# Two chained transformer blocks on one core: three input projections compute their gate columns earlier, the exponential's table is loaded beside the last chunk, row squares are taken by halves, and an embedding's first sums move to VectorE

**Trace summary.** One profiled execution on the slowest core, in us unless ns is written; L12 is line 12 of the kernel. 1 busy time (PEld: TensorE's weight loads), 2 busy tenths in 40 slices (PEclk: granted clock), 3 DMA queues, 4 the chain that ended last, 5 costly groups with the idle time before them and its releaser, 6 DMA issues.

```text
span 1592.5 us, 24799 instructions
## 1 busy us (share of the span) xinstructions
PE 1525.2 (96%) x9192; PEld 1300.7 (82%) x9192; DVE 896.7 (56%) x2039; ACT 663.5 (42%) x1352; POOL 574.1 (36%) x335
## 2 busy tenths in 40 slices
PE   5999999999999999999999999987999999999998
PEld 3788978998998878888988788965788778877787
DVE  4575787666665365933742789056321499817312
ACT  3322355444554353335642423456423432346332
POOL 1233235900001553547615344422344444430244
PEclk9999999999999999999999999999999999999999
DMA  9421213331013333331003332300123223210322
GB/s 326 118 65 55 75 54 94 94 101 34 28 41 120 106 106 93 93 93 41 28 14 96 91 95 84 89 27 28 54 80 102 80 93 105 93 53 2 96 90 93
DMA packets 102630, 128.60 MB, mean 81 GB/s; under 512 B 10544, under 2 KB 60656, under 8 KB 102512
## 3 DMA queue, kind: packets, MB, share of 16 engines
q1 hardware_dynamic: 102512, 127.01, 25.8%
HBM read 124.90 MB, written 2.10 MB: 80 GB/s over the span
## 4 chain that ended last, share of the span: by engine, by line
PE 84%; DVE 7%; ACT 3%; issue 3%; POOL 1%; DMA 1%; SPq 1%; DVEq 0%; ACTq 0%; POOLq 0%
PE psum L973 19%; PE psum L975 19%; PE psum L974 19%; PE psum L1203 8%; PE psum L1191 4%; PE psum L943 3%; PE psum L1120 2%; PE psum L1165 1%; PE psum L1168 1%; PE psum L1055 1%; PE psum L1172 1%; PE psum L1267 1%; PE psum L1166 1%; PE psum L1169 1%; PE psum L1170 1%
## 5 line engine op out<-in xcount | busy, mean ns | idle before, releaser
L2153 POOL TENSOR_TENSOR wlo<-wraw,whi 128x1024 fp32r<-128x1024 f32 (+4 forms) x177 | 411.3, 2325 | 911.1 <-ACT whi L1311 907.8
L1311 ACT ACTIVATE whi<-wraw 128x1024 fp32r<-128x1024 f32 (+4 forms) x177 | 180.5, 1020 | 465.6 <-PE psum L975 460.0
L973 PE MATMUL psum<-whi,h2h 128*128 128x512 f32 (+2 forms) x800 | 309.3, 387 | 5.2 <-POOL wlo L2153 4.1
L975 PE MATMUL psum<-whi,h2l 128*128 128x512 f32 (+2 forms) x800 | 305.1, 381 | 0.0
L974 PE MATMUL psum<-wlo,h2h 128*128 128x512 f32 (+2 forms) x800 | 304.9, 381 | 0.0
L973 PE MATMUL psum<-whi,hTh 128*128 128x512 f32 (+2 forms) x500 | 191.6, 383 | 3.4 <-DVE hTl L1769 2.4
L975 PE MATMUL psum<-whi,hTl 128*128 128x512 f32 (+2 forms) x500 | 186.3, 373 | 0.0
L974 PE MATMUL psum<-wlo,hTh 128*128 128x512 f32 (+2 forms) x500 | 186.0, 372 | 0.0
L973 PEld LDWEIGHTS psum<-whi,h2h 128*128 128x128 f32 x800 | 150.3, 188 | 31.8 <-POOL wlo L2153 5.8
L975 PEld LDWEIGHTS psum<-whi,h2l 128*128 128x128 f32 x800 | 150.2, 188 | 26.7
L974 PEld LDWEIGHTS psum<-wlo,h2h 128*128 128x128 f32 x800 | 150.4, 188 | 25.0
(11 more groups left out here) (317 smaller groups left out, 2642.7 us busy)
## 6 DMA issues: line engine op xcount, KB each, us to landing
wraw<-mod_w_in SPq DMA_DIRECT2D x32, 512.0 KB, 3.8
wraw<-w_in_odd_in SPq DMA_DIRECT2D x32, 512.0 KB, 3.4
wraw<-cd_w_in_in SPq DMA_DIRECT2D x24, 512.0 KB, 3.6
wraw<-w_in_even_in SPq DMA_DIRECT2D x20, 512.0 KB, 3.8
wraw<-ab_w_in_in SPq DMA_DIRECT2D x16, 512.0 KB, 4.0
wraw<-ab_w_out_in SPq DMA_DIRECT2D x16, 512.0 KB, 3.7
wraw<-w_ple_gate_in SPq DMA_DIRECT2D x16, 512.0 KB, 3.9
mod_w_even<-mod_w_in SPq DMA_DIRECT2D x8, 512.0 KB, 10.3
```

The costliest lines, as they stand in the source:

```text
L973: eng.matmul(dst, a[0], ww[0], start=first, stop=False)
L975: mm = eng.matmul(dst, a[1], ww[0], start=False, stop=last_)
L1311: eng.activation(hi_of(u)[:, :, 0:w], wraw[:, u["id"] % RAW, :, 0:w], ACT.Copy).then_inc(*to("split_hi", u["id"]))
L2153: eng.tensor_tensor(lo_of(u)[:, :, 0:w], wraw[:, u["id"] % RAW, :, 0:w], f32(hi_of(u)[:, :, 0:w]), ALU.subtract)\
```

**Starting point.**

| what | value |
|---|---|
| time, median of 3 runs (lowest to highest) | 1593.31 us (1593.22 to 1593.99) |
| profiled execution: its own time, its span | 1594.28 us, 1592.5 us |
| TensorE matmul busy | 1525.2 us, 96% |
| VectorE, ScalarE, GpSimd busy | 896.7 (56%), 663.5 (42%), 574.1 us (36%) |
| granted TensorE clock, 40 slices | 9 tenths or more in each |
| chain that ended last, by engine | PE 84%, DVE 7%, ACT 3%, issue 3%, POOL 1% |

**Computes.**

```python
# layer 2 (window attention and a short convolution)
q, k, v, gb, gcc, gh, gate = split_cols(h @ w_in, CD_SPLIT)
oc = joint_window_attention(rope(rmsnorm(q)), rope(rmsnorm(k)), v, kc, vc, sink)
od = gb * short_conv(gcc * gh, conv_w)
x = x + mod_gate * ((concat([oc, od]) * silu(gate)) @ w_out)

# layer 3 (differential and forgetting attention)
qa, ka, va, qb, kb, vb, f_logit, z = jnp.split(rms_norm(h, norm_g) @ w_in, cuts, axis=-1)
oa = rms_norm(diff_attention(...), subln_g) * (1.0 - lam_init)
ob = fox_attention(qb, kb, vb, cumsum(log_sigmoid(f_logit + b_forget)))
h = h + (concat([oa, ob]) * silu(z)) @ w_out
h = h + (p_i @ w_ple) * sigmoid(h @ w_gate)      # embedding

# layer 4 (dilated window attention), then an embedding as above
q, k, v, z = jnp.split(rms_norm(h, norm_g) @ w_in, 4, axis=-1)
h = h + (dilated(q, k, v) * silu(z)) @ w_out
```

**Change tried.** The chunk order of three projections changes: in layer 2 the two gate chunks (Silu) come before the three convolution chunks (copies); in layer 3 the gate chunks come before the two chunks of values; in layer 4 the gate chunks come before the values. ScalarE loads the exponential's table by a small Exp activation in the middle of the last chunk instead of after the projection. The row squares of layers 3 and 4, before one task of two column halves beside the last unit of the first chunk, become two tasks at earlier units. The embedding's first 512 columns after layer 3 are summed on VectorE for all four tiles; their even tiles were GpSimd's. Names of chunks in waits follow the new numbers.

```diff
         stage("in2", [proj(win2[:, 0:512], XT, "hT", ("act", "win_q")), proj(win2[:, 512:768], ALL, "hT", ("act", "win_kv")),
+                      proj(win2[:, 2304:2816], XT, "hT", ("act", "z0")),
+                      proj(win2[:, 2816:3328], XT, "hT", ("act", "col_z"), form="col"),
                       proj(win2[:, 768:1280], XT, "hT", ("act", "col_b"), form="col"),
                       proj(win2[:, 1280:1792], XT, "hT", ("act", "col_c"), form="col"),
-                      proj(win2[:, 1792:2304], XT, "hT", ("act", "col_h"), form="col"),
-                      proj(win2[:, 2304:2816], XT, "hT", ("act", "z0")),
-                      proj(win2[:, 2816:3328], XT, "hT", ("act", "col_z"), form="col")])
+                      proj(win2[:, 1792:2304], XT, "hT", ("act", "col_h"), form="col")])
-        EVEN = ["qa", "ka", "va", "qb", "kb", "vb"]
-        stage("in3", [proj(win3[:, i * 512:(i + 1) * 512], XT, "h2", ("act", n_)) for i, n_ in enumerate(EVEN[:5])]
-              + [proj(win3[:, a:b], XT, "h2", ("act", (a, b))) for a, b in ((2560, 2946), (2946, 3332), (3332, 3716), (3716, 4100))])
+        EVEN = [("qa", 0, 512), ("ka", 512, 1024), ("qb", 1536, 2048), ("kb", 2048, 2560), ("vf", 2946, 3332), ("zl", 3332, 3716),
+                ("zh", 3716, 4100), ("va", 1024, 1536), ("vb", 2560, 2946)]
+        stage("in3", [proj(win3[:, a:b], XT, "h2", ("act", n_)) for n_, a, b in EVEN])
-        stage("in4", [proj(win4[:, i * 512:(i + 1) * 512], XT, "h2", ("act", n_)) for i, n_ in enumerate(ODD)]
-              + [proj(win4[:, 3072:3584], XT, "h2", ("act", "z0")), proj(win4[:, 3584:4096], XT, "h2", ("act", "z1"))])
+        ODD = [("q0", 0), ("q1", 512), ("k0", 1024), ("k1", 1536), ("z0", 3072), ("z1", 3584), ("v0", 2048), ("v1", 2560)]
+        stage("in4", [proj(win4[:, a:a + 512], XT, "h2", ("act", n_)) for n_, a in ODD])
...
-            return t % 2 == 0 and (stage_name != "out1" or (t in XT and j == 0))
+            return t % 2 == 0 and (stage_name != "out1" or (t in XT and j == 0)) and (stage_name, j) != ("ple3", 0)
...
-            values_of = {"diff": ("in32",), "fox": ("in35", "in36"), "odd": ("in44", "in45")}
+            values_of = {"diff": ("in37",), "fox": ("in38", "in34"), "odd": ("in46", "in47")}
...
-            products("in2", beside=lambda where: square_rows("2", CT) if where == ("in2", 0, 0) else None)
-            exp_table()
+            def window_work(where):
+                if where == ("in2", 0, 0):
+                    square_rows("2", CT)
+                if where == ("in2", 6, 1):
+                    exp_table()
+            products("in2", beside=window_work)
             attention("win")
             def log_gates(where):
-                if where == ("in3", 0, 3):
-                    square_rows("3", XT)
+                if where in (("out2", 1, 2), ("in3", 0, 2)):
+                    square_rows("3", XT, (int(where[0] == "in3"),))
+                if where == ("in3", 8, 1):
+                    exp_table()
                 if where == ("in3", 7, 2):
...
             products("out2", "in3", beside=log_gates)
-            exp_table()
             pair_attention()
-            products("out3", "sig3", "ple3", "in4", beside=lambda where: square_rows("4", XT) if where == ("in4", 0, 3) else None)
-            exp_table()
+            def odd_squares(where):
+                if where in (("in4", 0, 0), ("in4", 0, 2)):
+                    square_rows("4", XT, (where[2] // 2,))
+                if where == ("in4", 6, 1):
+                    exp_table()
+            products("out3", "sig3", "ple3", "in4", beside=odd_squares)
             attention("odd")
```

More of the change, by code:

```diff
@@ L290, in build @@
         stage("in2", [proj(win2[:, 0:512], XT, "hT", ("act", "win_q")), proj(win2[:, 512:768], ALL, "hT", ("act", "win_kv")),
+                      proj(win2[:, 2304:2816], XT, "hT", ("act", "z0")),
+                      proj(win2[:, 2816:3328], XT, "hT", ("act", "col_z"), form="col"),
                       proj(win2[:, 768:1280], XT, "hT", ("act", "col_b"), form="col"),
                       proj(win2[:, 1280:1792], XT, "hT", ("act", "col_c"), form="col"),
-                      proj(win2[:, 1792:2304], XT, "hT", ("act", "col_h"), form="col"),
-                      proj(win2[:, 2304:2816], XT, "hT", ("act", "z0")),
-                      proj(win2[:, 2816:3328], XT, "hT", ("act", "col_z"), form="col")])
+                      proj(win2[:, 1792:2304], XT, "hT", ("act", "col_h"), form="col")])
         stage("out2", [proj(wout2[:, 0:512], XT, "hT", ("dve", "res0")), proj(wout2[:, 512:1024], XT, "hT", ("dve", "res1"))])
-        EVEN = ["qa", "ka", "va", "qb", "kb", "vb"]
-        stage("in3", [proj(win3[:, i * 512:(i + 1) * 512], XT, "h2", ("act", n_)) for i, n_ in enumerate(EVEN[:5])]
-              + [proj(win3[:, a:b], XT, "h2", ("act", (a, b))) for a, b in ((2560, 2946), (2946, 3332), (3332, 3716), (3716, 4100))])
+        EVEN = [("qa", 0, 512), ("ka", 512, 1024), ("qb", 1536, 2048), ("kb", 2048, 2560), ("vf", 2946, 3332), ("zl", 3332, 3716),
+                ("zh", 3716, 4100), ("va", 1024, 1536), ("vb", 2560, 2946)]
+        stage("in3", [proj(win3[:, a:b], XT, "h2", ("act", n_)) for n_, a, b in EVEN])
         stage("out3", [proj(wout3[:, 0:512], XT, "h2", ("dve", "add0")), proj(wout3[:, 512:1024], XT, "h2", ("dve", "add1"))])
-        ODD = ["q0", "q1", "k0", "k1", "v0", "v1"]
         def ple(i, tag):
@@ L808, in norm_ready @@
             by = {"gk": ["in12"], "gq": ["in11", "in12"], "cq": ["in10"], "ckv": ["in10"], "mq": ["up0", "up1"], "mk": ["up2", "up3"],
-                  "wk": ["in21"], "wq": ["in20"], "qa": ["in30"], "ka": ["in31"], "qb": ["in33"], "kb": ["in34"],
+                  "wk": ["in21"], "wq": ["in20"], "qa": ["in30"], "ka": ["in31"], "qb": ["in32"], "kb": ["in33"],
                   "q0": ["in40"], "q1": ["in41"], "k0": ["in42"], "k1": ["in43"], "sub": []}[name]
@@ L1332, in pieces @@
                     "qb": lambda: [copy(buf3[:, t, :])], "kb": lambda: [copy(buf4[:, t, :])],
-                    (2560, 2946): lambda: [copy(buf5[:, t, 0:386])],
-                    (2946, 3332): lambda: [copy(buf5[:, t, 386:512]), copy(flog[:, t, :], 126), z(130, 386)],
-                    (3332, 3716): lambda: [z(0, 384, 256)], (3716, 4100): lambda: [z(0, 384, 640)],
+                    "vb": lambda: [copy(buf5[:, t, 0:386])],
+                    "vf": lambda: [copy(buf5[:, t, 386:512]), copy(flog[:, t, :], 126), z(130, 386)],
+                    "zl": lambda: [z(0, 384, 256)], "zh": lambda: [z(0, 384, 640)],
                     "q0": lambda: [copy(buf0[:, t, :])], "q1": lambda: [copy(buf1[:, t, :])], "k0": lambda: [copy(buf2[:, t, :])],
@@ L2119, in _ @@
             for t in XT:
-                eng.wait_ge(*at(*evac_of("in36", t)))
+                eng.wait_ge(*at(*evac_of("in34", t)))
             after_last()
@@ L2204, in conv @@
                 for c in range(NX):
-                    for n_ in ("in22", "in23", "in24", "in26"):
+                    for n_ in ("in23", "in24", "in25", "in26"):
                         eng.wait_ge(*at("evac_act", (n_, c)))
@@ L2226, in sub_norms @@
                 for t in XT:
-                    for n_ in ("in36", "in37"):
+                    for n_ in ("in34", "in35"):
                         eng.wait_ge(*at(*evac_of(n_, t)))
```

**Outcome.** Change in run time: -0.2%.

The change takes 1589.71 us (median; 1588.69 to 1592.28) against 1593.23 us before (1591.71 to 1594.45): the ratio is 0.998 with a 95% interval of 0.9974 to 0.9987, about 3.5 us faster. The profiled execution after took 1592.28 us itself, with a span of 1590.5 us; it is the longest of its runs, so its span shows less of the gain (2.0 us) than the medians.

What follows compares the result with a forecast made beforehand. TensorE, at full clock, was taken to bound the kernel, with only its pauses to win. Squares 4.0, embedding 0.9 and table loads 0.6, 0.4 and 0.1 sum to 6.0 us: 1593.3 becomes 1587.3 us, range 1584.3 to 1590.3.

Steps and rivals of the forecast that it cites:

- Squares: First chunks of layer-3 and layer-4 projections: root ready before the last product, TensorE's 2.07 and 1.97 us idle gone; 4.0 us.
- Embedding: At the embedding, VectorE's sums are ready sooner, but low parts queue behind evacuation; 0.9 us of TensorE's 2.05 us idle.
- Table loads: Loads of 1.28 us leave attention starts, partly returned: 0.6 us window attention, 0.4 layer 3, 0.1 layer 4.
- way to end slower: Layer 4's early squares push GpSimd's sums past the transposes, value waits outweigh table loads: 1597 us; chance of slower 0.06.

**Why the prediction was right in its range and wrong in a step.**

**The main cause of the outcome is the row squares by halves.** With that part alone the kernel took 1589.17 us, ratio 0.9977 (0.9968 to 0.9986), and with the order of chunks and the table loads alone 1596.16 us, ratio 1.002 (1.0011 to 1.0028). The whole change took 1589.71 us, against 1593.23 us before and a forecast of 1587.3 us. That lies in the forecast's range, 0.6 us from its upper end, but the gain is 3.5 us and not 6.0.

**Squares, 4.0 us forecast.** The step was: with the inverse roots ready before the first chunk's last product, TensorE's idle 2.07 us in layer 3 and 1.97 us in layer 4 vanish. In layer 3 it held: between kernels that differ there only in the squares, layer 2's output projection and layer 3's input projection together went from 228.16 to 225.42 us, 2.7 us. That is some more than the idle time, since a wait also breaks the overlap of the products: they start 0.23 us apart, though each takes 0.39 us, and across the two waits the starts lay 1.32 and 1.59 us apart, with 0.50 us for the product behind each wait. In layer 4 the idle time vanished too, but its input projection won only 1.15 us (179.55 to 178.40). The first half's squares, 2.55 us on ScalarE, stood ahead of a weight split, GpSimd did its low part and its two sums that much later, and TensorE's transposes waited 1.0 us for these. With these squares put beside the next unit of weights the stage took 176.80 us, 2.75 us less than before, so their place cost 1.6 us. The prediction knew this chain, but as a way in which the whole would end slower and not as a term of the sum. That the two layers' 3.85 us come so near to 4.0 is luck: layer 3 gave 0.7 us more than was counted and layer 4 0.8 us less.

**Embedding, 0.9 us forecast.** The step was: the sums on VectorE are ready sooner, but the operand's low parts queue behind VectorE's other evacuations. The output projection of layer 3 with the embedding went from 109.70 to 108.75 us, 0.95 us, and it did so in all three profiles that have these sums; without them it was 109.66 and 109.67. TensorE waits 0.3 us for VectorE's sums, where it waited 0.9 us for GpSimd's, and still 0.8 us for the low parts, where it was 1.1. This term was right; the sums had no run of their own.

**Table loads, 1.1 us forecast.** This is the step that failed. It was: with the exponential's table loaded beside the last chunk, 0.6 us comes off layer 2's window attention, 0.4 us off layer 3's attentions and 0.1 us off layer 4's. What came was about nothing at the first, and 1.3 and 0.7 us lost at the starts of the others.

- In layers 3 and 4 the wait was named and undersized. With the values' columns last, TensorE awaits the last evacuation before its first score, 1.4 and 1.3 us by its waits. The time from the last product to the first product with values grew from 8.41 to 9.69 us and from 5.19 to 5.91 us. With that wait moved to the first product that reads the values these were 8.46 and 4.63 us. So without the wait the absent load is worth 0.56 us in layer 4 and nothing in layer 3, where VectorE's four maxima, side by side with the load, left it only 0.24 us of the chain. The forecast took only a part of the load's 1.28 us, since TensorE must still make its scores and transposes, but did not look at VectorE, whose slack of 0.24 us was the bound in layer 3.
- At the window attention the load did leave the path: the first masked maximum of the chain came at 736.82 instead of 737.66 us, although the projection ended 0.26 us later. By 760 us this was lost again to a subtraction on VectorE: the attention took 84.37 us, against 84.46 us with the old order and the clock at its upper level. In the timelines of VectorE and GpSimd after it reads

```profile
754.23 1.68 DVE L2119 TENSOR_TENSOR hTl<-rz,hTh 128x512 fp32r<-128x512 f32 x1
```

```profile
754.08 1.29 POOL L2220 TENSOR_TENSOR rx<-rx,cq 128x512 f32<-128x512 f32 x1
755.47 1.88 POOL L2222 TENSOR_SCALAR cq<-rx,conv_w 128x512 f32<-128x512 f32 x1
```

and before

```profile
755.08 0.68 DVE L2107 TENSOR_TENSOR hTl<-rz,hTh 128x512 fp32r<-128x512 f32 x1
```

```profile
753.80 1.27 POOL L2208 TENSOR_TENSOR rx<-rx,cq 128x512 f32<-128x512 f32 x1
755.17 2.02 POOL L2210 TENSOR_SCALAR cq<-rx,conv_w 128x512 f32<-128x512 f32 x1
```

VectorE, now earlier by what had been won, starts its subtraction while GpSimd is inside a two-input operation, and takes 1.68 us instead of 0.68. All four profiled kernels whose layer 2 projection has its gate columns first show 1.66 to 1.69 us, both with the old order 0.68 us. No run moved GpSimd's operation alone, but the traces have more such cases. The next subtraction of this kind starts inside a two-input operation of GpSimd in all six profiles, the kernel before included, and takes 1.35 to 1.39 us; the two after that meet no work of GpSimd and take 0.68 us. Each slowed one ends 0.54 or 0.55 us after GpSimd's operation, as if it had hardly begun until then. The Trainium skill, page "GPSIMD Engine Reference", section "8. Key points", says that GpSimd shares its SBUF interfaces with VectorE, with contention for VectorE instructions that have two SBUF inputs; this subtraction has two, and the 1.0 us agrees with that.

In sum: 2.7 and 1.15 us from the squares and 0.95 us from the sums, less 1.3 and 0.7 us at the attentions' starts, come to 2.8 us. (With the new order layer 2's output and layer 3's input projection are also 0.35 us longer, 225.42 against 225.07 us; why is open.) The table loads, forecast at 1.1 us won and measured at 2.0 us lost, are most of the distance to the forecast's 6.0 us. Both parts of the prediction's way to end slower came, at 1.6 us for the place of the first squares and 2.0 us for the waits for values less what the loads gave, but the squares outweighed them. The medians say 3.5, with an interval from about 2.1 to 4.1 us; the stretches of lower clock below are of the size of what is left, and no run separates them. The medians of the parts do not add up closely either: 3.7 us won with the squares alone, 3.3 us lost with the order and the tables alone and 0.95 us for the sums make 1.4 us won. The intervals of the first two, 2.2 to 5.1 and 1.8 to 4.5 us, are too wide to say more, and the stages are the better measure of each part.

**What to carry to other kernels.**

A load or a copy that the chain of waits names is worth no more than the slack of the next engine that waits for it: look in that engine's timeline at how long it stood idle for it, 0.24 us in layer 3 for 1.28 us of load. When columns are put last in a projection, look who awaits them, and let the wait stand at the first instruction that reads them. A side task that is moved ahead in an in-order engine delays all behind it: follow the next item in its list to the engines that it feeds before the move is counted as free.

**What the runs showed of the hardware.**

The granted TensorE clock differed in the same stretch between kernels, apart from what had been changed there. Windows of the kernel before, of the change, and of the change with layer 4's first squares one unit later:

```profile
815.00:825.00 10.00, 9.46 (x49) 8.06 (x50) 2.54 (x8) 1.86 (x4) 0.00 (x0) 0.83 0.00 0
1052.00:1060.00 8.00, 7.39 (x24) 3.94 (x23) 5.47 (x19) 4.60 (x16) 0.00 (x0) 0.57 0.00 0
1090.00:1100.00 10.00, 8.80 (x66) 7.26 (x65) 7.11 (x26) 7.43 (x25) 1.04 (x1) 1.00 0.00 0
```

```profile
815.00:825.00 10.00, 9.37 (x55) 7.95 (x56) 2.79 (x8) 2.00 (x5) 0.00 (x0) 1.00 0.01 2
1052.00:1060.00 8.00, 6.79 (x29) 4.70 (x27) 5.42 (x21) 4.35 (x15) 0.00 (x0) 0.57 0.00 0
1090.00:1100.00 10.00, 9.62 (x55) 7.85 (x55) 5.35 (x21) 6.29 (x21) 1.04 (x1) 0.83 0.00 0
```

```profile
1052.00:1060.00 8.00, 5.67 (x38) 3.81 (x37) 6.58 (x25) 6.43 (x20) 0.00 (x0) 1.00 0.00 0
```

A value between 0.5 and 1 is a stretch partly at the lower level, 1.2 of 2.4 GHz. In the change eight products of layer 3's attentions took 1.71 us at about 1091 us, where the kernel before needed 0.89 us; TensorE had been busy 7.63 us of the 10 from 1080 to 1090 us (7.79 in the kernel before, which kept its clock). The stretch at 815 us cost about 1.6 us in the kernel with the values awaited late, which has the same 0.83 there as the kernel before: 84.89 against the change's 84.37 us in the window attention and 226.49 against 225.42 us in the projections behind it. That is nearly half of what the whole change gained, so a single profiled span says little about a change of this size. Of the change's seventeen runs the five with a mean granted clock of 0.995 to 0.997 took 1590.28 to 1592.28 us, the twelve with 0.998 or 0.999 took 1588.69 to 1590.04 us.

The exponential's table load takes 1.28 us, and ScalarE's next activation starts 0.01 us after it (1048.59 and 1.28 against 1049.88 us); the evacuation ahead of it ends at 1048.57 us. The Trainium skill, page "ScalarE: Activation LUTs", section "What ACT_TABLE_LOAD costs", puts the load at about 1283 ns, which agrees, and a drain of about 1380 ns with it, for which these times leave no room; here the measurement decides.
